# Clearing the semaphores of finished stages inside later blocks

## What was changed

Both calls of `clear_sems`, with their barriers, are gone. The semaphores of a finished stage are kept in `M["past_sems"]`, and GpSimd clears them at the start of its list in a later block: those of pooling in the front of layer 0, those of layer 0 in the projections, those of the projections and of the new tokens' sequences in the prompt heads. The list is empty in the front of layer 1, and the semaphores of the prompt heads and `unit_in` are no longer cleared by the kernel.

```diff
@@ -155,9 +155,11 @@
         with weight_ring(nc, M, 0):
             M["ahead"] = Ahead(nc, M)
             with region(nc, M, "a", RING * 2 * D, 11776):
+                lasting, M["sems"] = M["sems"], []
                 pool_mixer(nc, I, O, M)
+            M["past_sems"], M["sems"] = M["sems"], lasting
             ffn(nc, I, O, M, 0)
-        clear_sems(nc, M)
+        M["past_sems"], M["sems"] = M["sems"], []
         with region(nc, M, "b", 0, ARENA - Map.UPPER), nc.sbuf_tensor("attention_constants", [P, NCONST["CA"]], F32) as CA:
             M["CA"] = CA
             M["sems"] += M["kv_in"]
@@ -165,8 +167,6 @@
             M["ring"] = piece(M, 0, P, RING, 2, D)
             M["wo_in"], M["wo_late"] = new_sem(nc, M, "w_o_landed"), new_sem(nc, M, "w_o_rest_landed")
             stage_attention(nc, I, O, M)
-        clear_sems(nc, M)
-        M["sems"] += M["unit_in"]
         with weight_ring(nc, M, 1):
             ffn(nc, I, O, M, 1)
 
@@ -200,11 +200,11 @@
     return M["sems"][-1]
 
 
-def clear_sems(nc, M):
-
-    nc.clear_and_free_semaphores(M["sems"])
-    M["sems"] = []
-    nc.all_engine_barrier()
+def clear_past(nc, M):
+
+
+    nc.clear_and_free_semaphores(M["past_sems"])
+    M["past_sems"] = []
 
 
 def const(M, name, rows=P):
@@ -607,6 +607,7 @@
 
         @block.gpsimd
         def _(pool):
+            clear_past(nc, M)
             nc.gpsimd.tensor_tensor(WR, WR, M["gT"][:, (1, 4)[layer], :].unsqueeze(2).broadcast_to([P, KD, 32]), ALU.mult)\
                 .then_inc(w_scaled, 1)
 
@@ -1278,8 +1279,11 @@
     M["gained"], M["rooted"] = new_sem(nc, M, "head_gains_entered"), new_sem(nc, M, "head_roots_ready")
     M["roped"] = new_sem(nc, M, "rows_roped")
     project(nc, I, O, M)
+    past, M["sems"] = M["sems"], [M["wo_in"], M["wo_late"]]
     prompt = PromptHeads(nc, M)
+    lasting, M["sems"] = M["sems"], [s for s in past if s not in (M["wo_in"], M["wo_late"])]
     samples(nc, I, O, M, prompt)
+    M["past_sems"], M["sems"] = M["sems"], lasting
     attend_prompt(nc, I, M, prompt)
 
 
@@ -2483,6 +2488,10 @@
         router_in = sem("router_weights_landed")
         block = ctx.enter_context(nc.Block())
 
+        @block.gpsimd
+        def _(pool):
+            clear_past(nc, M)
+
         @block.sync
         def _(sp):
             load_output_weights(sp, I, M, 1)
```

## The computation

```python
def trunk(x, pos, pool_prev, kv_past, win_prev, params):
    ...
    for layer in range(DEPTH):                       # DEPTH = 2
        if layer < N_A_LAYERS:                       # layer 0
            xn = rms_norm(h, norm_mix[layer])
            ...
            h = h + pool_mix(ext, n_prev, pool_w[layer], pool_scale[layer])
        else:                                        # layer 1
            if ctx is None:
                ctx = build_shared_kv(h, pos, kv_past, win_prev, ...)
            xn = rms_norm(h, norm_mix[layer])
            h = h + nsa_mix(xn, pos, ctx, w_qg[bi], q_norm[bi], w_o[bi])
        h = h + hmoe(rms_norm(h, norm_ffn[layer]), router_group[layer], router_expert[layer],
                     w_gate_up[layer], w_down[layer])
    return h, ...
```

## Baseline

| | before |
|---|---|
| median of 3 runs | 951.28 us (945.64 to 956.44) |
| profiled execution: its own time / its span | 943.18 us / 941.3 us |
| PE busy | 878.1 us (93%) |
| DVE / ACT busy | 342.2 us (36%) / 275.5 us (29%) |
| POOL busy | 31.9 us (3%), 112 instructions |
| largest DMA queue | 279.41 MB, 75.2% of 16 engines' span |

### One profiled run, no edit

One profiled execution on the slowest core, in us unless ns is written; L12 is line 12 of the kernel. 1 busy time (PEld: TensorE's weight loads), 2 busy tenths in 40 slices (PEclk: granted clock), 3 DMA queues, 4 the chain that ended last, 5 costly groups with the idle time before them and its releaser, 6 DMA issues. The chain is left out here.

```text
span 941.3 us, 14367 instructions
## 1 busy us (share of the span) xinstructions
PE 878.1 (93%) x5366; PEld 477.3 (51%) x5367; DVE 342.2 (36%) x1030; ACT 275.5 (29%) x611; POOL 31.9 (3%) x112
## 2 busy tenths in 40 slices
PE   4999999999998899999999998699988999999996
PEld 3887443454433544449866665455455344453333
DVE  2334022212222504246345555768444122312223
ACT  2132211131110211241467574566233111221111
POOL 0000000000000000014101110000000000000000
PEclk9999999999999999999999997999999999999999
DMA  9996999999999924446886646290055999999994
GB/s 297 372 367 256 377 418 421 418 421 418 420 418 424 404 72 175 187 169 215 296 287 226 239 178 225 86 421 38 1 192 215 418 421 418 422 418 421 417 421 190
DMA packets 66920, 287.07 MB, mean 305 GB/s; under 512 B 10448, under 2 KB 18000, under 8 KB 41239
## 3 DMA queue, kind: packets, MB, share of 16 engines
q1 hardware_dynamic: 64623, 279.41, 75.2%
q10 hardware_dynamic: 2224, 6.69, 1.9%
HBM read 279.06 MB, written 15.50 MB: 313 GB/s over the span
## 5 line engine op out<-in xcount | busy, mean ns | idle before, releaser
L991 PE MATMUL bank<-arena 128*64 128x512 f32 x1024 | 224.4, 593 | 3.9 <-DMA arena<-in_gate_up_units 3.9
L991 PEld LDWEIGHTS bank<-arena 128*64 128x64 f32 x1024 | 72.8, 137 | 151.4 <-issue 140.7
L1028 PE MATMUL bank<-arena,moe_hiddenT 128*64 128x512 f32 x512 | 114.1, 596 | 2.1 <-DMA arena<-in_down_units 2.0
L1181 DVE TENSOR_TENSOR moe_hidden<-moe_silu,bank 128x256 f32<-128x256 f32 x32 | 13.5, 421 | 240.8 <-ACT moe_silu L1117 240.8
L1117 ACT ACTIVATE moe_silu<-bank 128x256 f32<-128x256 f32 x32 | 12.3, 384 | 206.0 <-PE bank L991 206.0
L1028 PEld LDWEIGHTS bank<-arena,moe_hiddenT 128*64 128x64 f32 x512 | 35.7, 137 | 67.4 <-issue 66.2
L302 PE MATMUL bank<-arena 128*128 128x256 f32 x192 | 47.8, 411 | 14.5 <-DMA arena<-in_pages_raw 12.8
L1204 DVE TENSOR_TENSOR residual<-bank,residual 128x512 f32<-128x512 f32 (+1 forms) x96 | 58.8, 680 | 0.2 <-PE bank L1050 0.2
L1195 DVE SCALAR_TENSOR_TENSOR moe_down_parts<-bank,moe_slot_weight,moe_down_parts 128x512 fp32r<-128x512 f32 x32 | 24.0, 751 | 95.3 <-ACT moe_down_parts L1139 95.3
L1050 PE MATMUL bank<-moe_down_parts,moe_scatter 128*128 128x512 f32 (+1 forms) x192 | 51.8, 407 | 0.0
L1139 ACT ACTIVATE moe_down_parts<-bank,moe_slot_weight 128x512 fp32r<-128x512 f32 x32 | 22.0, 687 | 96.9 <-PE bank L1028 96.9
(11 more groups left out here) (331 smaller groups left out, 1065.0 us busy)
## 6 DMA issues: line engine op xcount, KB each, us to landing
arena<-in_gate_up_units SPq DMA_DIRECT2D x128, 1024.0 KB, 21.6
arena<-in_down_units SPq DMA_DIRECT2D x64, 1024.0 KB, 25.0
arena<-in_pages_raw SPq DMA_DIRECT2D x32, 256.0 KB, 4.2
arena<-in_pages_sel SPq DMA_DIRECT2D x32, 256.0 KB, 5.5
upper_b<-in_pages_sel SPq DMA_DIRECT2D x32, 256.0 KB, 5.5
out_new_win_sample<-in_state_win SPq DMA_DIRECT2D x1, 8064.0 KB
arena<-in_kv_columns SPq DMA_DIRECT2D x3, 2048.0 KB, 32.5
upper_b<-in_pages_raw SPq DMA_DIRECT2D x24, 256.0 KB, 5.2
```

What stands on the lines that cost most here:

```text
L991: last = pe.matmul(ps[e % 2][g * CAP:(g + 1) * CAP, :], XS[:, k, x * CAP:(x + 1) * CAP], w[:, :, g, :], start=(k == 0), stop=(k == KD - 1))
L1028: last = pe.matmul(ps[3 + half][x * CAP:(x + 1) * CAP, :], HT[:, x, c, m * CAP:(m + 1) * CAP], RW[:, place_of(layer, n + x), c, half * 512 ...
L1181: V.tensor_tensor(HR[:, e % 2, :], SIL[:, e % 2, :], ps[e % 2][:, FH:], ALU.mult).then_inc(hid, 1)
```

## Expected

At the two stage ends only the hand-over between blocks, with every engine at a barrier, was taken to bound the kernel. Savings of 1.30 and 1.25 us gave 951.28 - 2.55 = 948.7 us, range 943.5 to 953.5 us.

## Measured

Run time went down by 0.78%.

| | before | after |
|---|---|---|
| median, runs taken side by side | 948.07 us (19 runs, 937.99 to 956.44) | 937.99 us (19 runs, 935.89 to 942.95) |
| ratio | | 0.9922, 95% interval 0.9895 to 0.9949 |
| profiled execution: its own time / its span | 943.18 us / 941.3 us | 940.08 us / 938.3 us |
| PE busy | 878.1 us (93%) | 877.5 us (94%) |
| DVE / ACT busy | 342.2 / 275.5 us | 341.8 / 275.8 us |

The kernel became faster by 0.8%, about 7.4 us (0.0078 x 948.07), with an interval of 4.8 to 10 us; 2.55 us were forecast. The ratio leaves out the executions that lie more than 1.5% above the fastest of their kernel, three of the 19 of before and none of after; the medians are 10.1 us apart and the means of all executions 8.8 us. The spread changed too: before, the 19 times lie within 18.5 us, after within 7.1 us.

What follows compares the result with a forecast made beforehand.

Steps and rivals of the forecast that it cites:

- the hand-overs themselves: At both stage ends, waits between blocks of 1.68 and 1.63 us would each shrink to an ordinary hand-over of 0.38 us.
- the clear in the front of layer 0: First feed-forward front: the clear ahead of the router scaling on GpSimd would fit within 6.7 us of slack.
- the first hand-over: End of layer 0, vector engine's last add to TensorE's first transpose of attention: 1.68 us would become 0.38, saving 1.30 us.
- everything behind it moves forward by that much: Both stage ends: nothing of the next stage, loads included, starts before the barrier, so the 2.55 us saved shortens the path.
- the range: Whole kernel: 943.5 to 953.5 us, since the three times of before spread by 10.8 us.
- the second end: End of attention, filler matmuls to first transpose of the last feed-forward stage: 1.63 us would become 0.38, saving 1.25 us.

## Review

### Why the prediction was wrong

The forecast was 948.7 us, in a range of 943.5 to 953.5: 2.55 us less than before, made of 1.30 us at the end of layer 0 (the first end) and 1.25 us at the end of attention (the second), with everything behind moving forward by that much. Measured was a median of 937.99 us and a ratio of 0.9922, about 7.4 us less. Some 3.2 us of the distance from 948.7 to 937.99 lie in the base: the three times of before had a median of 951.28 us, the nineteen taken beside the changed kernel 948.07.

**The main cause.** The gain comes from the first end alone, and most of it from far behind it. In attention a product needs compression weights, which ScalarE loads; SyncE loads raw pages of the cache at about the same time. With the clear at the first end and the loads left as they were, three of four traces show the product waiting 1.45 to 2.65 us for weights that landed late, and in two of them TensorE then ran some 17 us at half clock. Two executions of the very same kernel before show the price: 943.18 us without the wait, 953.23 us with it, attention 371.11 and 381.31 us, 10.2 us more. Without the clear at this end no trace of three shows the wait. With the first end changed alone the ratio is 0.9925 (0.9895 to 0.9954), with the second alone 1.0021 (0.9986 to 1.0055). With all clears and barriers kept, and only the raw page loads held behind the compression weights so that they can't delay them, the ratio is 0.993 (0.9901 to 0.9959), some 6.6 us. Over 40 executions of the three kernels without the clear at the first end none is above 946 us; of 32 executions of the kernel before that ran beside two of them, 20 are above 948 us.

**Right: the hand-overs themselves.** The forecast took them to shrink from 1.68 and 1.63 us to 0.38. They became 0.56 and 0.30 us, together 2.45 us less, and the clear in the front of layer 0 delays nothing there: the router scaling that stands behind it still ends 6.7 us before it is read.

**Wrong: that the first hand-over is worth only its own length.** TensorE idled 2.50 us there, and the 16 transposes behind it took 3.57 us; at the end of attention, with 1.63 us of idle time, 24 such transposes took 2.58 us. Both numbers stood in the rows of before, and say that the first stage started at half clock. The four traces with an idle time of 2.49 or 2.50 us have transposes of 3.40 to 3.57 us, the four with 1.20 to 1.70 us have 1.94 us. So from the last add to the first projection matmul the change saves 5.09 - 2.57 = 2.52 us, twice what was forecast for this end. The Trainium skill, TensorE: Matmul & The Clock Gate, section "What's actually happening", says that the default state is throttled and activity releases the throttle; the eight traces agree in so far as the clock fell behind the longer idle time and stayed whole behind the shorter.

**Wrong: "everything behind it moves forward by that much".** This step took the stage for one chain that starts at the barrier. It has two that run side by side. TensorE's projections end in the issue of the compression weights; a row of loads and stores through SyncE, counted from the same barrier, ends in the issue of the raw pages. (The first projection weights had even been issued ahead of the barrier, from 279.83 us on in the trace of before.) What matters is which comes first. The clear itself holds back both chains, but the half clock behind it only TensorE's: the weights were issued 99.13 us after SyncE's first load in the four traces with a whole clock behind the first end, and 100.25 to 100.46 us in the four with half clock, 1.1 to 1.3 us later. With the clear, the pages led the weights by 0.46 to 3.58 us in the four traces whose order was not forced; in the three with a lead of 0.87 us and more the weights took 9.3 to 10.2 us to land, and the product waited. Without the clear the pages led by -0.03 to 0.43 us, the weights took 6.7 to 7.0 us, and there is no wait. What the wait costs varies. Waits of 1.73 and 2.65 us, in executions of 953.23 and 950.68 us, were followed by half clock, and attention took 381.31 and 379.55 us, 10.2 and 8.4 us more than the 371.16 us of the changed kernel. A wait of 1.45 us, in the trace with only the second end changed, was not followed by half clock at once: there attention took 371.73 us, 0.6 us more. The same page of the Trainium skill, section "HAM oscillation — how this bites in real kernels", describes a wait for a DMA after which the matmuls start cold; the traces of 953.23 and 950.68 us agree, with a granted clock of 0.50 behind their waits, and the one with the wait of 1.45 us does not.

The profile that the forecast was read from is of an execution without this wait. One trace gave no sign that the 18 us between the times of before had a cause that the change could touch; the range was set by the spread of three times as if it were noise.

**Wrong: the second end.** From the fillers to the first transpose it is 1.3 us shorter, and nothing came of it. From the last add of attention to the first expert matmul it is 33.58 to 33.86 us in the five traces with the second clear and 33.96, 35.32 and 36.14 us in the three without. In these three the clock falls within the front of layer 1 (0.87 and 0.79 in the stretches behind the end, in the changed kernel); in the five others it is whole for 20 us from the first transpose on. What was saved is given back.

**What adds up.** 2.5 us at the first end, by rows; nothing, or a loss of up to 2.3 us, at the second; the rest of the 7.4 us, some 5 us and more, is left for the wait that no longer arises. Taking the wait away alone gave 6.6 us, with an interval of 3.9 to 9.4 us, which fits. How many executions of before have the wait was not counted: only two of that kernel were traced, one with it and one without.

**Open.** The half clock at the first end explains 1.1 to 1.3 us of the pages' lead, and it is not the whole reason for the wait: with ten filler matmuls in place of six and the clear kept the clock was whole there, and still the lead was 1.82 us and four of twelve executions were above 950 us. The rest lies in SyncE's chain, whose pages came 96.75 to 99.98 us after its first load with the clear and 98.70 to 99.16 us without. Two things in it stand in the traces. Its second store of projected rows was issued 2.85 us after its load of the query gains had landed, in all eight, and these gains landed 46.2 to 49.0 us after its first load. And its first two loads took 2.52 to 2.89 us to issue in the three kernels in which GpSimd clears semaphores at the start of this block, 1.38 to 1.70 us in the five in which it does not. So a clear that moved into the block may hold the pages back, and with that help the order; no run tested it. Nor was it shown why the clock falls in the front of layer 1 only where the second clear is gone, nor what makes the longest times without the clear at the first end: two of twelve executions with that end alone changed took 945.64 and 945.95 us, at a mean granted clock of 0.977 and 0.978, and neither was traced.

### What to carry to other kernels

A gap in front of a stage can cost more than its length, as the 2.5 us of idle TensorE did here: look at the first matmuls behind it, compare their length with the same ones elsewhere, and count the half clock in. A stage whose loads are not held by its matmuls has an order of arrival; a delay that hits one side only can flip it, so look for weights that land just in time. Where the times of a kernel spread by 2% while its trace looks clean, take a second trace, of a long execution, before calling the spread noise.

### What the hardware showed that was not expected

- The clear of a stage's semaphores took some 0.8 us of a hand-over, a barrier of all engines some 0.3 us (1.68, 0.88 and 0.56 us with both, with the barrier alone, and with neither); at the second end it was some 1.0 and 0.3 us (1.63, 0.63 and 0.30 us).
- An idle time of 2.49 to 2.50 us behind the filler matmuls was followed by half clock in four of four traces, one of 1.20 to 1.70 us in none of four at the same place.
- In two traces a wait of 1.73 or 2.65 us for weights was followed by some 17 us at half clock (stretches of 5 us at 0.78, 0.50, 0.50 and 0.52, and at 0.64, 0.50, 0.50 and 0.65), although TensorE was busy without a break from the end of the wait: 64 matmuls took 13.48 and 13.47 us in place of 7.26.
- Shortening an idle time of 1.63 us to 0.30, 0.30 and 0.63 us at the end of attention did not keep the clock up: in all three traces it fell in the front behind it, where it stayed whole in the five traces with 1.63 us.
